# A residual stream kept channels by tokens, mean squares summed over partitions, and the embedding gate moved behind the next tokens' SU blocks

## The chip, the cores and the metric

The kernel runs on the eight cores of one Trainium2 chip. Each core computes two sequences of 4096 tokens with the same program; the cores exchange nothing. The time is the device time of the slowest core, in microseconds. A core has a matrix engine (TensorE, PE), a vector engine (VectorE, DVE), an activation engine (ScalarE, ACT), a general engine (GpSimd, POOL), a queue of its own for transfers (SyncE, SP), and 16 DMA engines.

## The reference, cut to what matters

A decoder block of depth 1 on x of shape (16, 4096, 1024):

```
h    = rms_norm(x, g_mixer)                 # mean square over 1024 channels
q, k, v, ret_gate, su, sv, sgu_gate, merge_ret, merge_sgu = split(h @ w_in)
ret  = unit_norm(retention(rotary(q), rotary(k), v)) * silu(ret_gate)
sgu  = gelu(su) * (ws_causal @ unit_norm(gelu(sv)) + bs) * silu(sgu_gate)
merged = sigmoid(merge_ret) * (ret @ w_ret_out) + sigmoid(merge_sgu) * (sgu @ w_sgu_out)
x1   = x + merged @ w_out
x2   = x1 + sigmoid(rms_norm(x1, g_ple) @ w_ple_gate) * (p @ w_ple_proj)
out  = rms_norm(x2, g_final)
```

Retention runs over chunks of 128 tokens with a state carried from chunk to chunk; the spatial mixing is within chunks of 128.

## The kernel before

A core takes its 8192 tokens in 16 stages of 512 tokens, four chunks of 128 each. The weights are 24 blocks of 1024 by 512; a ring of four slots holds them in bf16. In stage 0 each block comes in f32 and is cast by the transfer (`cast_load`, line 917, issued by GpSimd), and SyncE copies each from its slot to a scratch tensor `wsc` in bf16 (line 1034); a slot is free for its next block once its last matmul has run and the copy has landed. From stage 1 on SyncE loads the blocks from `wsc` (line 1041). The order of the work is written out by hand for each engine, and every handover is a semaphore: `bank_full` and `bank_evac` for the eight PSUM banks, taken in a fixed order (`psum_groups`), and others by name.

A projection group is eight matmuls of 128 by 128 by 512: `proj` (line 337) has tokens on the output's partitions, `projT` (line 345) channels. A stage runs on PE in this order: `qk`, `su` (in two halves), `sv`, `sg`, `qt`, `mix`, `v`, `rg`, then the retention chunks (`ret_s`, `ret_a`, `ret_t`) with the merge gates `mg` between them, the branch outputs `os` and `or`, `d` (times w_out, line 418) and the embedding gate `eg` and `ep` (lines 441 and 447).

x, the residual `Xr` and the result lie tokens by channels. So the mean squares are taken per token along the free axis by ScalarE (line 543), GpSimd makes the root of each (line 910), and the normalised tiles are turned by PE with transposes against an identity (line 351): `at` for h (eight per chunk, put behind four of the output groups by `AT_BEHIND`), `dt` for x1 and `pt` for p (ten per chunk, between the `d` groups), `qt` for the rotated q and k. `rt`, which turns the retention result, stays. VectorE multiplies the gain in while it evicts a transpose (`a_tr` line 653, `d_tr` line 807).

In `mix` (lines 481 to 483) each of eight groups begins with a bias matmul on 2 partitions (`ones2`, `browr`), followed by four on 128. `sv` is normalised by VectorE (lines 691 to 699) with a root by GpSimd in the middle; PE waits for all four `svn_done` ahead of `mix`. ScalarE evicts `sg` into two buffers of `Bp`, each freed by VectorE's product `gated` (line 705).

Of the kernel before, what the change touches and what calls it, by code (L numbers as in the profile page):

```python
# [7 lines left out]
F32 = mybir.dt.float32  # L8
# [19 lines left out]
B_QK, B_SU = (0, 2), (1, 3)  # L28
B_SV, B_SG, B_V, B_RG = 4, 6, 8, 10
# [3 lines left out]
C_DT, C_XI, C_ZF, C_GF, C_GMIX, C_GPLE, C_END = 0, 512, 1024, 1536, 2560, 2568, 2576  # L33
W_MASK, W_WST, W_END = 0, 128, 640

# [6 lines left out]
AT_BEHIND = (7, 10, 13, 15)  # L42
# [7 lines left out]
def psum_groups(nst):  # L50
# [10 lines left out]
    for c in range(NCH):  # L61
        take(("at", 0, c))
    for s in range(nst):
        for j in range(2):
            for c in range(NCH):
                take(("qk", s, c, j))
            for dt in range(4 * j, 4 * j + 4):
                take(("su", s, dt))
        for c in range(NCH):
            take(("sv", s, c, 0))  # L70
            take(("sv", s, c, 1))
        for dt in range(8):
            take(("sg", s, dt))
        for c in range(NCH):
            take(("qt", s, c))
        for dt in range(8):
            take(("mix", s, dt))
        for st in ("v", "rg"):
            for c in range(NCH):
                take((st, s, c, 0))  # L80
                if (st, c) == ("rg", NCH - 1):
                    take(("rs", s, 0))
                take((st, s, c, 1))
# [14 lines left out]
        for i, (br, dt) in enumerate(OUTP):  # L98
            if i == 3:
                take(("rt", s, NCH - 1))  # L100
            take(("o" + br, s, dt))
            if s + 1 < nst and i in AT_BEHIND:
                take(("at", s + 1, AT_BEHIND.index(i)))
        for kind, c in (("d", 0), ("d", 1), ("t", 0), ("d", 2), ("t", 1), ("d", 3), ("t", 2), ("e", 0),
                        ("t", 3), ("e", 1), ("e", 2), ("e", 3)):
            if kind == "d":
                take(("d", s, c, 0))
                take(("d", s, c, 1))
            elif kind == "t":
                take(("dt", s, c))  # L110
                take(("pt", s, c))
            else:
                for hf in range(2):
                    take(("eg", s, c, hf))
                    take(("ep", s, c, hf))
# [12 lines left out]

def block_last_group(s, b):

    if b < B_SV:
        return ("su", s, 2 * b + 1) if b % 2 else ("qk", s, 3, b // 2)
# [12 lines left out]
    if b < B_PG:  # L145
        return ("d", s, 3, b - B_WO)
    return ("eg", s, 3, b - B_PG)


def build_program(decay, nst=NST):  # L150
    nc = bass.Bass("TRN2", target_bir_lowering=False)

    x_d = nc.dram_tensor("x", [TOK, D], F32, kind="ExternalInput").ap()
    p_d = nc.dram_tensor("p", [TOK, PLE], F32, kind="ExternalInput").ap()
    wall_d = nc.dram_tensor("wall", [NBLK, 128, 8, 512], F32, kind="ExternalInput").ap()
    wpp_d = nc.dram_tensor("wpp", [128, 2, 1024], F32, kind="ExternalInput").ap()
    cpack_d = nc.dram_tensor("cpack", [128, C_END], F32, kind="ExternalInput").ap()
    wspack_d = nc.dram_tensor("wspack", [128, W_END], F32, kind="ExternalInput").ap()
    cstab_d = nc.dram_tensor("cstab", [8, 128, 3 * 4 * 64], F32, kind="ExternalInput").ap()
    ident_d = nc.dram_tensor("ident", [128, 128], F32, kind="ExternalInput").ap()  # L160
    bs2_d = nc.dram_tensor("bs2", [2, 512], F32, kind="ExternalInput").ap()
    out_d = nc.dram_tensor("out", [TOK, D], F32, kind="ExternalOutput").ap()
    wsc_d = nc.dram_tensor("wsc", [NBLK, 128, 8, 512], BF16, kind="Internal").ap()

    with ExitStack() as es:
# [8 lines left out]
        def sems(name, n):  # L174
            return [sem(f"{name}{i}") for i in range(n)]

        cpk = sb("cpk", [128, C_END], F32)
        ident = sb("identb", [128, 128], BF16)
        wsT = sb("wsT", [128, 512], BF16)
        ones2 = sb("ones2", [2, 128], BF16)  # L180
        browr = sb("browr", [2, 4, 512], BF16)
        mh = sb("mh", [128, 8], F32)
# [4 lines left out]
        Xr = sb("Xr", [128, 4, 1024], F32)  # L187
        Hp = sb("Hp", [128, 5, 1024], BF16)
        Bp = sb("Bp", [128, 2, 512], BF16)
        sigl = sb("sigl", [128, 8, 512], BF16)  # L190
        junk = sb("junk", [128, 1024], BF16)
# [11 lines left out]
        H1T = sb("h1T", [128, 3, 1024], BF16)  # L203
        Pb = sb("pb", [128, 3, 256], BF16)
        PT = sb("pT", [128, 3, 256], BF16)
        CS = sb("cs", [128, 2, 768], F32)
        st_a = sb("st_a", [128, 4, 2], F32)
        st_d = sb("st_d", [128, 4, 2], F32)
        st_e = sb("st_e", [128, 4, 2], F32)
# [7 lines left out]
        U = psum_table(nst)  # L217

# [4 lines left out]
        xr_in = sems("xr_in", 4)  # L223
        xr_out = sems("xr_out", 4)
        p_in = sems("p_in", 3)
        cs_in = sems("cs_in", 2)
# [3 lines left out]
        bs_in, id_in, ws_in, cpk_in, wpp_in = sem("bs_in"), sem("id_in"), sem("ws_in"), sem("cpk_in"), sem("wpp_in")  # L230
# [3 lines left out]
        a_h, sq_done = sem("a_h"), sem("sq_done")  # L234

        ms_done = sem("ms_done")
        a_rstd, d_rstd, e_rstd, sv_rstd, ret_rstd = (sem("a_rstd"), sem("d_rstd"), sem("e_rstd"), sem("sv_rstd"),
                                                     sem("ret_rstd"))
        kz_done, xadd_done, state_zero = sem("kz_done"), sem("xadd_done"), sem("state_zero")

        rope_done, sv_stats, sv_aggr, sv_eps, svn_done = (sem("rope_done"), sem("sv_stats"), sem("sv_aggr"),
                                                          sem("sv_eps"), sem("svn_done"))
        gated, state_done, rt_stats, rt_aggr, ret_eps, rgs_done = (sem("gated"), sem("state_done"), sem("rt_stats"),
                                                                   sem("rt_aggr"), sem("ret_eps"), sem("rgs_done"))
        gated_r, xo_done = sem("gated_r"), sem("xo_done")
# [9 lines left out]
        def bankof(*name):  # L255
            return bank[U[name][0]]

        def slot_in(s, b):

            k = b % NRING  # L260
            if s == 0:
                return ring_cast[k], 16 * (b // NRING + 1)
            return ring_in[k], 16 * ((s - 1) * (NBLK // NRING) + b // NRING + 1)

        def blk(b):
            return v3(ring[:, b % NRING], 8, 512)
# [4 lines left out]
        def sq(kind, s, c):  # L271

            first = 4 + 12 * s + (4 if s + 1 < nst else 0)
            return sq_done, {"a": c if s == 0 else 4 + 12 * (s - 1) + c, "d": first + c, "e": first + 4 + c}[kind] + 1

        def roped(s, c, j):

            return 8 * s + 4 * j + c + 1

        def cs4(s):  # L280
            return CS[:, s % 2].rearrange("p (t c f) -> p t c f", t=3, c=4, f=64)

# [5 lines left out]

        DTm = cpk[:, C_DT:C_XI]
        XIm = v3(cpk[:, C_XI:C_ZF], 4, 128)  # L290
        ZFm = cpk[:, C_ZF:C_GF]
        GFm = cpk[:, C_GF:C_GMIX]
        GMIX = cpk[:, C_GMIX:C_GPLE]
        GPLE = cpk[:, C_GPLE:C_END]
        bs2, hi2f, lo2f, hi2 = F2[0:2, 0, :], F2[0:2, 1, :], F2[0:2, 2, :], Bp[0:2, 0, :]
        wsp = Fp[:, 0, :]

        def hp_h(s, c):

# [847 lines left out]
```

## Time and profile before

| | us |
|---|---|
| two runs of the kernel, lowest and highest | 3151.16, 3242.54 |
| their median | 3196.85 |
| the profiled execution | 3150.05 |
| its span on the slowest core (core 6; the others 3139.8 to 3144.6) | 3148.4 |
| TensorE busy | 3034.8 (96%) |
| VectorE busy | 1812.3 (58%) |
| ScalarE busy | 1023.7 (33%) |
| GpSimd busy | 589.5 (19%) |
| mean granted TensorE clock of that core | 0.985 |

The profile is of one execution. Times on engines count instructions at work; waits are idle time, put down to the semaphore that came last. The chain that ended last follows the work back from the last instruction, at each step to what released it. A granted clock of 1.00 is 2.4 GHz, and 0.50 is 1.2 GHz. Successive instructions of one engine overlap a little, so a group of them takes less than its number times the duration of one.

### The profile page before, as it was taken

What the parts mean: (1) busy time and instruction counts of PE and PEld (TensorE: products, weight loads), DVE (VectorE), ACT (ScalarE), POOL (GpSimd) and SP (SyncE); (2) the same over time, 40 slices, a digit from 0 to 9 for tenths busy, and PEclk for the clock granted to TensorE, in tenths of its full rate; (3) what the DMA queues carried; (4) which work ended last, traced back from release to release, by engine and by line L of the source; (5) the groups of instructions that cost most, each with busy time, mean ns of one, the idle gap of its engine ahead of it and who ended that gap; (6) DMA issues with size and microseconds to landing.
All of it is one profiled execution on the core that took longest, in us unless ns stands there. A gap on an engine that the chain in (4) does not pass through costs nothing.

```text
span 3148.4 us, 50434 instructions; the slowest of 8 cores (3139.8 to 3148.4 us)
## 1 busy us (share of the span) xinstructions
PE 3034.8 (96%) x16081; PEld 1485.9 (47%) x16384; DVE 1812.3 (58%) x3718; ACT 1023.7 (33%) x1584; POOL 589.5 (19%) x868
## 2 busy tenths in 40 slices
PE   4888999999999999999999999999999999999997
PEld 2343454545445454454544445454454544445453
DVE  3355475564646657476565656657476464656655
ACT  1222333323333333333423333333333423323331
POOL 1113022130211303012130211302112130211302
PEclk9989999999999999999999999999999999999999
DMA  8998444544545445454554445445454554445433
GB/s 206 209 230 239 150 167 161 183 173 166 176 149 195 175 159 185 143 187 161 182 175 166 159 166 195 167 151 194 142 195 161 182 175 164 155 159 201 169 122 123
DMA packets 98753, 544.47 MB, mean 173 GB/s; under 512 B 11074, under 2 KB 19266, under 8 KB 46148
## 3 DMA queue, kind: packets, MB, share of 16 engines
q1 hardware_dynamic: 76324, 477.74, 42.6%
q0 software_dynamic: 22176, 63.48, 9.4%
q8 instruction: 144, 2.36, 0.3%
q14 instruction: 109, 0.89, 0.1%
HBM read 512.37 MB, written 58.72 MB: 181 GB/s over the span
## 4 chain that ended last, share of the span: by engine, by line
PE 92%; DMA 6%; issue 1%; DVE 1%; POOL 0%; SPq 0%; ACT 0%; DVEq 0%; POOLq 0%; ACTq 0%
PE bank L345 40%; PE bank L337 27%; PE bank L441 7%; PE bank L418 7%; PE bank L351 4%; DMA ring<-wall 2%; PE bank L447 2%; DMA Xr<-x 1%; PE bank L483 1%; DMA cpk<-cpack 1%; PE bank L481 1%; DMA wsc<-ring 1%; PE bank L375 1%; PE bank L376 1%; PE bank L384 1%
## 5 line engine op out<-in xcount | busy, mean ns | idle before, releaser
L337 PE MATMUL bank<-ring,hT 128*128 128x512 bf16 x4000 | 908.6, 385 | 12.6 <-DMA ring<-wall 6.0
L345 PE MATMUL bank<-hT,ring 128*128 128x512 bf16 x4000 | 890.3, 379 | 6.1 <-issue 0.2
L337 PEld LDWEIGHTS bank<-ring,hT 128*128 128x128 bf16 x4096 | 403.9, 99 | 498.2 <-issue 34.3
L345 PEld LDWEIGHTS bank<-hT,ring 128*128 128x128 bf16 x4096 | 398.5, 98 | 470.1 <-issue 1.4
L543 ACT ACTIVATE junk<-Xr 128x1024 bf16<-128x1024 f32 x128 | 134.9, 1054 | 543.6 <-DVE Xr L799 460.9
L978 POOL TENSOR_TENSOR st_rs<-st_rs,mh 128x4 f32<-128x4 f32 x64 | 64.8, 1013 | 1158.8 <-DVE st_rs L748 1158.8
L718 DVE TENSOR_TENSOR Bp<-bank,cpk 128x512 bf16<-128x512 f32 x64 | 43.9, 686 | 406.4 <-PE bank L361 406.4
L441 PE MATMUL bank<-ring,h1T 128*128 128x512 bf16 x992 | 241.2, 381 | 1.7
L418 PE MATMUL bank<-ring,mergedT 128*128 128x512 bf16 x993 | 230.6, 382 | 9.0 <-DMA ring<-wall 6.5
L345 PE MATMUL bank<-retT,ring 128*128 128x512 bf16 x1023 | 238.2, 381 | 0.1
L345 PE MATMUL bank<-gu,ring 128*128 128x512 bf16 x977 | 234.7, 380 | 2.5
L351 PE MATMUL bank<-identb,Hp 128*128 128x128 bf16 x2048 | 150.2, 221 | 56.5 <-ACT Hp L555 54.2
L351 PEld LDWEIGHTS bank<-identb,Hp 128*128 128x128 bf16 x2048 | 131.3, 98 | 99.4 <-issue 62.3
L938 POOL TENSOR_TENSOR Xr<-Xr,F 128x512 f32<-128x512 f32 x128 | 161.0, 1271 | 61.8 <-DVE F L819 61.0
L575 ACT ACTIVATE vbuf<-bank 128x512 bf16<-128x512 f32 x128 | 76.4, 597 | 276.6 <-PE bank L337 276.6
L418 PEld LDWEIGHTS bank<-ring,mergedT 128*128 128x128 bf16 x1024 | 97.7, 98 | 123.6 <-issue 20.6
L691 DVE BATCH_NORM_STATS2 sv<-Fp 128x6 f32<-128x512 f32 x128 | 85.8, 689 | 119.2 <-ACT Fp L575 119.2
L345 PEld LDWEIGHTS bank<-retT,ring 128*128 128x128 bf16 x1024 | 99.3, 98 | 114.7 <-issue 1.7
L441 PEld LDWEIGHTS bank<-ring,h1T 128*128 128x128 bf16 x1024 | 99.1, 98 | 114.6 <-issue 1.9
L345 PEld LDWEIGHTS bank<-gu,ring 128*128 128x128 bf16 x1024 | 99.1, 98 | 114.1 <-issue 1.3
L824 DVE SCALAR_TENSOR_TENSOR Xr<-Xr,st_e,cpk 128x1024 f32<-128x1024 f32 x64 | 82.1, 1283 | 119.7 <-POOL st_e L910 119.7
L575 ACT ACTIVATE gu<-bank 128x512 bf16<-128x512 f32 x128 | 74.7, 597 | 231.6 <-PE bank L345 231.4
(85 smaller groups left out, 3386.5 us busy)
## 6 DMA issues: line engine op xcount, KB each, us to landing
ring<-wsc SPq DMA_DIRECT2D x360, 1024.0 KB, 6.0
Fp<-x SPq DMA_DIRECT2D x64, 512.0 KB, 10.5
Xr<-x SPq DMA_DIRECT2D x64, 512.0 KB, 8.6
out<-Xr POOLq DMA_DIRECT2D x64, 512.0 KB, 5.2
ring<-wall POOLq DMA_DIRECT2D x24, 1024.0 KB, 17.6
wsc<-ring SPq DMA_DIRECT2D x24, 1024.0 KB, 17.1
cs<-cstab SPq DMA_DIRECT2D x16, 384.0 KB, 8.1
pb<-p POOLq DMA_DIRECT2D x64, 64.0 KB, 3.5
```

Source lines behind the costliest of these rows:

```text
L337: ins = h.matmul(o, lhsT=hv[:, kt, chunk(c)], rhs=w[:, kt, :], start=(kt == 0), stop=(kt == 7))
L345: ins = h.matmul(o, lhsT=w[:, kt, chunk(m)], rhs=src[:, kt, :], start=(kt == 0), stop=(kt == 7))
L351: ins = h.transpose(out=pb[:, chunk(k)], in_=src[:, chunk(k)], identity=ident[:])
L418: ins = h.matmul(o, lhsT=mergedT[:, kt, chunk(c)], rhs=w[:, kt, :], start=(i == 0), stop=(i == 7))
L441: ins = h.matmul(o, lhsT=h1[:, kt, :], rhs=w[:, kt, :], start=(kt == 0), stop=(kt == 7))
L447: ins = h.matmul(o, lhsT=pt[:, k2, :], rhs=wpp[:, k2, half(hf)], start=(k2 == 0), stop=(k2 == 1))
L543: h.activation(out=junk[:], in_=src, func=AF.Square, accum_out=st[:, 0:1]).then_inc(sq_done, 1)
L575: h.activation(out=out, in_=bank[k][:], func=func).then_inc(bank_evac[k], 1)
L691: h.bn_stats(out=sv12[:, c, hf * 6:(hf + 1) * 6], in_=Fp[:, c, half(hf)]).then_inc(sv_stats, 1)
L824: h.scalar_tensor_tensor(out=Xr[:, c], in0=Xr[:, c], scalar=st_e[:, c, 1:2], in1=GFm, op0=ALU.mult, op1=ALU.mult).then_inc(xo_done, 1)
L938: h.tensor_tensor(out=Xr[:, c, half(hf)], in0=Xr[:, c, half(hf)], in1=F2[:, i % 4], op=ALU.add).then_inc(xadd_done, 1)
L978: h.tensor_tensor(out=st_rs[:, c, 4:8], in0=st_rs[:, c, 0:4], in1=mh[:, 0:4], op=ALU.pow).then_inc(ret_rstd, 1)
```

## The change

The host turns x and p before the launch and turns the result back, so that x, `Xr`, h, x1, the gate stage and the result lie channels by tokens in the kernel.

- Mean squares are then sums over partitions: ScalarE squares each of eight pieces of 128 channels by 512 tokens (`square`), VectorE adds them up in bf16 (`add_square`), one PE matmul with a 128 by 128 matrix of 1/1024 sums over partitions and spreads the result to all of them (`mean_square`), ScalarE makes the root as Exp(-0.5 Ln) of it (`root`), and VectorE multiplies piece, gain and root in one pass (`h_piece`, `h1_piece`, `out_piece`). There are three of these norms a stage: `na`, `nd`, `nf`.
- The transposes `at`, `dt` and `pt` go. q is projected channels by tokens and rotated there, with halves of 64 partitions swapped (`q_mul`), so only k is still transposed (`kt`, 16 instead of 32).
- `d` and the gate use `projT`'s orientation. The gate stage of s runs in stage s + 1 behind both `su` blocks, with its two weight blocks at that place in the stream (`weight_stream`); `su` comes first in a stage, then the gate, q, k, `nf`, `sv`.
- `sv`, `v` and `rg` run half by half instead of chunk by chunk, so that a weight block is finished before the next begins.
- `mix` has its bias on 128 partitions, of which 126 are zero.
- A block is copied to `wsc` in stage 0, 1, 2 or 3 (`COPY_AT`), and is loaded in f32 with a cast up to that stage: 24, 20, 16 and 8 blocks in stages 0 to 3. `cpk` is smaller and loaded later, and the first casts wait for the first x.

```diff
-B_QK, B_SU = (0, 2), (1, 3)
-B_SV, B_SG, B_V, B_RG = 4, 6, 8, 10
+B_SU0, B_SU1, B_Q, B_K, B_SV, B_SG, B_V, B_RG = 0, 1, 2, 3, 4, 6, 8, 10
+COPY_AT = [(3, 2, 1, 2, 0, 3)[b % 6] for b in range(NBLK)]
...
+            def mean_square(kind, s):
+                q = norm(kind, s)
+                o = claim("n" + kind, s)
+                h.wait_ge(acc_done, added(q, 7))
+                done(h.matmul(o, lhsT=mean[:], rhs=ACC[:, q % 2, :], start=True, stop=True), "n" + kind, s)
...
+            for s in range(nst):
+                hv = hTv(s)
+                for m in range(8):
+                    su(s, m)
+                    if s > 0 and m == 1:
+                        mean_square("d", s - 1)
+                if s > 0:
+                    for m in range(8):
+                        e_st(s - 1, m)
+                for hd in range(4):
+                    projT(("q", s, hd), hv, s, B_Q, hd)
+                for c in range(NCH):
+                    proj(("k", s, c), s, c, B_K)
+                if s > 0:
+                    mean_square("f", s - 1)
...
-                    h.matmul(o, lhsT=ones2[0:2, :], rhs=browr[0:2, g, :], start=True, stop=False)
+                    h.matmul(v3(o, 4, 128), lhsT=ones[:], rhs=brow[:, chunk(g)].unsqueeze(1).to_broadcast([128, 4, 128]), start=True,
+                             stop=False)
...
+                        if s + 1 < nst and (c, hf) == (1, 0):
+                            mean_square("a", s + 1)
...
+            def root(kind, s):
+                h.wait_ge(*full("n" + kind, s))
+                h.activation(out=bank[k][:], in_=bank[k][:], func=AF.Ln, bias=eps[:]).then_inc(ln_done, 1)
+                h.wait_ge(ln_done, q + 1)
...
+                h.activation(out=RR[:, q % 2, :], in_=bank[k][:], func=AF.Exp, scale=-0.5).then_inc(bank_evac[k], 1)
...
+                for hf in range(2):
+                    for c in range(NCH):
                         evict(("v", s, c, hf), vbuf[:, c, half(hf)], AF.Copy)
+                        if nxt:
+                            a_sq(s + 1, 4 * hf + c)
+                if nxt:
+                    root("a", s + 1)
...
+                if s > 0:
+                    add_square("d", s - 1, 7)
+                    root("d", s - 1)
+                    for m in range(8):
+                        h1_piece(s - 1, m)
+                    for m in range(8):
+                        ple(s - 1, m)
+                        if m >= 3:
+                            add_square("f", s - 1, m - 2)
+                q_mul(s, 0)
+                for hd in range(1, 4):
+                    q_mul(s, hd)
+                    q_add(s, hd - 1)
+                    if s > 0 and hd < 3:
+                        add_square("f", s - 1, 5 + hd)
+                q_add(s, 3)
...
+                if s > 0:
+                    root("f", s - 1)
+                    for m in range(8):
+                        out_piece(s - 1, m)
                 for c in range(NCH):
-                    sv(s, c)
+                    sv_st(s, c, 0)
+                for hd in range(4):
+                    q_xi(s, hd)
+                for c in range(NCH):
+                    sv_st(s, c, 1)
+                    sv_norm(s, c)
                 for dt in range(8):
                     sg(s, dt)
-                for c in range(NCH):
-                    qk_tr(s, c)
                 for dt in range(8):
                     mix(s, dt)
+                if nxt:
+                    for m in range(1, 8):
+                        add_square("a", s + 1, m)
+                    root("a", s + 1)
+                    for m in range(8):
+                        h_piece(s + 1, m)
...
+            h.wait_ge(x_in[1], 16)
+            load(0)
+            h.wait_ge(x_in[3], 16)
+            for i in range(1, NRING):
+                load(i)
...
+                behind(s, B_SV)
                 for c in range(NCH):
+                    sv_root(s, c)
+                behind(s, B_SV + 1)
```

`behind` on GpSimd issues the cast load four places further on in the stream, and `turn` on SyncE the copy of a block or the bf16 load four places on; both wait for the last group of the block that leaves the slot. On ScalarE `root("d")` stands ahead of the `su` evictions, `root("f")` between the gate and the `sv` evictions, and two evictions of k's transposes (`k_t`) behind the `sg` evictions.

## Rows read from the trace of the kernel before

**Rows 1.** The page: the span, busy time of the engines, chain by engine
```profile
span 3148.4 us, 50434 instructions; the slowest of 8 cores (3139.8 to 3148.4 us)
...
PE 3034.8 (96%) x16081; PEld 1485.9 (47%) x16384; DVE 1812.3 (58%) x3718; ACT 1023.7 (33%) x1584; POOL 589.5 (19%) x868
...
PE 92%; DMA 6%; issue 1%; DVE 1%; POOL 0%; SPq 0%; ACT 0%; DVEq 0%; POOLq 0%; ACTq 0%
```

**Rows 2.** Windows: stage 0, 1 and 3: length, busy, PEclk, DMA share, GB/s
```profile
0.00:287.00 287.00, 209.19 (x1038) 99.87 (x1058) 116.92 (x237) 70.17 (x107) 48.19 (x83) 0.92 0.97 219
286.87:478.50 191.63, 190.38 (x1006) 93.12 (x1024) 112.83 (x232) 63.94 (x100) 35.68 (x53) 0.98 0.49 169
...
670.08:858.73 188.65, 187.52 (x1007) 92.19 (x1024) 112.82 (x232) 63.96 (x100) 35.72 (x53) 1.00 0.49 172
```

**Rows 3.** Waits of PE: total us, times, longest; first and tenth of 11
```profile
PE bank L351 <- ACT Hp L555: 54.2, 2, 44.7
...
PE bank L418 <- DVE mergedT L791: 0.3, 1, 0.3
```

**Rows 4.** DMA, 0 to 290 us: packets, MB, engines' share; issues to landing
```profile
q0 software_dynamic: 4464, 26.51, 58.6%
q1 hardware_dynamic: 6213, 37.19, 37.8%
...
ring<-wall POOLq DMA_DIRECT2D x24, 1024.0 KB, 17.6
```

**Rows 5.** Chain in stage 0: start us, us, what
```profile
8.06 39.79 DMA cpk<-cpack
```

**Rows 6.** Chain in stage 1
```profile
342.29 1.79 PE bank L351 x32
344.07 0.32 PE bank L481
344.39 0.33 PE bank L483 x4
...
441.23 3.45 PE bank L345 x16
...
456.27 0.56 PE bank L351 x10
```

**Rows 7.** Windows of 5 us at the end of `mix` in stage 1
```profile
341.87:346.87 5.00, 5.00 (x55) 3.23 (x53) 3.79 (x7) 0.60 (x1) 0.00 (x0) 1.00 0.66 213
346.87:351.87 5.00, 4.78 (x24) 2.23 (x25) 5.00 (x10) 0.00 (x0) 0.00 (x0) 0.59 0.00 2
```

**Rows 8.** Groups by line: count, busy, mean ns, idle before
```profile
L672 DVE TENSOR_TENSOR Fp<-bank,cs 128x512 f32<-128x512 f32 x128 | 87.6, 685 | 27.9 <-PE bank L337 27.9
...
L824 DVE SCALAR_TENSOR_TENSOR Xr<-Xr,st_e,cpk 128x1024 f32<-128x1024 f32 x64 | 82.1, 1283 | 119.7 <-POOL st_e L910 119.7
...
L575 ACT ACTIVATE rg<-bank 128x512 bf16<-128x512 f32 x128 | 76.4, 597 | 155.2 <-PE bank L337 155.2
...
L580 ACT ACTIVATE retT<-bank 128x1024 bf16<-128x1024 bf16 x64 | 65.5, 1024 | 146.1 <-PE bank L351 146.1
...
L575 ACT ACT_TABLE_LOAD x47 | 60.3, 1283 | 82.9 <-PE bank L345 82.9
...
L705 DVE TENSOR_TENSOR gu<-gu,Bp 128x512 bf16<-128x512 bf16 x128 | 54.4, 425 | 125.7 <-ACT Bp L575 123.3
...
L673 DVE TENSOR_TENSOR Fp<-bank,cs 128x256 f32<-128x256 f32 x128 | 53.0, 414 | 0.0
...
L483 PEld LDWEIGHTS bank<-wsT,vbuf 128*128 128x128 bf16 x512 | 30.0, 100 | 30.9 <-issue 30.9
```

**Rows 9.** Timeline of VectorE in `sv` of stage 2: start us, us, what
```profile
513.41 1.28 DVE L691 BATCH_NORM_STATS2 sv<-Fp 128x6 f32<-128x512 f32 x2
...
516.79 1.35 DVE L691 BATCH_NORM_STATS2 sv<-Fp 128x6 f32<-128x512 f32 x2
```

**Rows 10.** Timeline of PE: its last matmuls
```profile
3129.97 0.59 PE L447 MATMUL bank<-wppb,pT 128*128 128x512 bf16 x2
```

More of the change, by code:

```diff
@@ L101, in psum_groups @@
             take(("o" + br, s, dt))
[L102 to L115, printed above, removed]
+        for m in range(8):
+            take(("d", s, m))
+    take(("nd", nst - 1))
+    for m in range(8):
+        take(("eg", nst - 1, m))
+        take(("ep", nst - 1, m))
+    take(("nf", nst - 1))
     return out
@@ L637, in _ @@
[L637 to L643 removed]
+                for m in range(8):
+                    d_sq(s, m)
+            root("d", nst - 1)
+            for m in range(8):
+                gate(nst - 1, m)
+                if m >= 1:
+                    f_sq(nst - 1, m - 1)
+            f_sq(nst - 1, 7)
+            root("f", nst - 1)
@@ L826, in _ @@
+            h.wait_ge(gpk_in, 16)
+            for m in range(1, 8):
+                add_square("a", 0, m)
+            root("a", 0)
+            for m in range(8):
+                h_piece(0, m)
             h.wait_ge(ws_in, 16)
@@ L951, in _, with load, behind @@
-            h.wait_ge(const_pool, 2)
-            for c in range(NCH):
-                rstd(st_a[:, c], "a", 0, c, a_rstd)
-            h.wait_ge(cpk_in, 16)
-            for s in range(nst):
-                nxt = s + 1 < nst
-                release(s, 2)
-                if s > 0:
+            def load(i):
+                s, b = STREAM[i]
+                h.dma_start(out=v3(ring[:, i % NRING], 8, 512), in_=wall_d[b, :, :, :]).then_inc(ring_cast[i % NRING], 16)
+            def behind(s, b):
+                i = POS[(s, b)] + NRING
+                if i < len(STREAM) and as_f32(*STREAM[i]):
+                    h.wait_ge(*full(*block_last_group(s, b)))
+                    if s == COPY_AT[b]:
+                        h.wait_ge(wsc_out[b], 16)
+                    load(i)
@@ L985, in _ @@
[L985 to L999 removed]
+                for b in range(B_SG, B_MR0):
+                    behind(s, b)
@@ new lines, in _ @@
+                load_p(s)
+                if s == 0:
+                    h.dma_start(out=wpp[:], in_=wpp_d[:, :, :]).then_inc(wpp_in, 16)
+                for c in range(NCH):
+                    ret_root(s, c)
+                    behind(s, B_MR0 + c)
+                for b in range(B_SO1, B_PG):
+                    behind(s, b)
+            s = nst - 1
+            for m in range(8):
+                x2_piece(s, m)
+            for hf in range(2):
+                store(s, hf)
+            for hf in range(2):
+                h.wait_ge(xr_out[hf], 16 * nst)
```

948 lines of the change are left out of this document (474 added, 474 removed).

## The prediction

> **What bounds the kernel now.** The page comes first: TensorE (PE) is busy 96% of the span and holds 92% of the chain that ended last [rows 1]. So a stage costs what PE has to run, plus PE's own waits. The list of PE's waits, sorted, has 11 lines: at its head 54.2 us for two transposes in stage 0, last but one 0.3 us for a merge [rows 3]. The table by stage shows two regimes [rows 2]. Up to 287 us the DMA engines are busy 0.97 of the time and PE 209 of 287 us; afterwards the DMA share is 0.49 and PE runs through. Stage 1 takes 191.63 us at a mean clock of 0.98, stage 3 takes 188.65 us at 1.00, with the same instructions and full PE: the difference is clock alone. A clean stage is therefore 188.65 us.
>
> The span splits as 286.87 (stage 0) + 2843.7 (stages 1 to 15, to the end of the last matmul at 3129.97 + 0.59 [rows 10]) + 17.8 (tail). Fifteen clean stages, the last without 32 transposes for a successor (1.8 us), are 2828; the other 15.7 us are clock. The profiled run took 3150.05 us, 1.65 beside the span. The median shown, 3196.85, lies between two runs of 3151.16 and 3242.54; the sum below is made against 3150. A difference of 2%, about what a measurement of this kernel can tell from no change, puts the borders at 3087 and 3213.
>
> **Transposes and mean squares on PE.** Per stage 32 transposes each for `at` and `dt`, 8 for `pt` and 16 of the 32 for `qt` go. 32 take 1.79 us and ten 0.56 [rows 6], so 0.056 each: 88 x 0.056 = 4.9 us less. Three matmuls of 512 columns come in; 16 of them take 3.45 us [rows 6], so 0.216 each: 0.65 more. The projections only swap operands and keep count and columns. Nothing covers this, as PE is the chain: -4.3 us a stage.
>
> **The bias matmul.** `mix` alternates one matmul on 2 rows (0.32 us) and four on 128 (0.33 us), eight times: 5.2 us [rows 6]. Columns alone would need 0.216 + 4 x 0.056 = 0.44, or 3.5 us. The weight load of L483 stands idle 30.9 us before 128 of its loads, 0.24 each, for "issue" alone [rows 8]: it does not run under the 2-row matmul, while other pairs of full height do run at the columns' price. With `ones` and `brow` on 128 rows I expect 3.5 us: -1.7 a stage. The bounds are 0 and -1.7; I take the second, as every full-height pair has that pitch. The Trainium skill (TensorE: Matmul & The Clock Gate, Why this matters for your kernels) states that a single matmul on few rows takes the same time as one on 128. By that rule the row's 0.32 would be 0.22 already, widening would gain nothing, and the sum would be 25 us higher, about 3075; the trace disagrees on the pair.
>
> A clean stage is then 188.65 - 4.3 - 1.7 = 182.7 us.
>
> **The clock.** In stage 1 the granted clock is 1.00 up to 346.87 and 0.59 in the next 5 us, the end of `mix` and the start of `v`, though PE was busy for all 5.00 us before [rows 7]. So not idle time but what runs in `mix` precedes the fall to 1.2 GHz. That stretch shrinks and has no 2-row matmuls any more, so I count 0 for stages 1 to 15 instead of 15.7. Bounds: 0, and a fall in every stage like that of stage 1, 191.63 - 188.65 = 3.0 us each (45 in all).
>
> **Norms and the delayed gate, against PE's clockwork.** Times now run from the first `su` matmul; a group of eight matmuls takes 1.73 us, the eight `su` groups 13.8. The last `x1` piece, its square and its addition need three handovers (0.69 + 0.6 + 0.43 [rows 8] and some 0.4), done at 2.1; PE asks for them at 3.45, behind two `su` groups. If that cover went, everything on PE would queue behind the one matmul. On ScalarE `root` (a table load of 1.28 and two passes of 0.6 [rows 8]; a second load if Ln and Exp do not share a table) is done at 6.6 to 7.9, and the `su` evictions queue behind it; PE needs its first bank back at 12.3. VectorE's eight `h1` pieces cost 0.64 each (a 1024-wide one is 1.28 [rows 8]; passes of 0.69 follow one another at 0.60 [rows 9]) and end at 12 to 13; the gate starts at 14.0. Gate groups take 2.16 each, to 31.3. So the stall of the old order is hidden by the `su` blocks: 0 to 1 us, taken as 0. The merge loses its `at` transposes as cover: the last `or` needs two passes, 1.65 us with their handover, and `d` asks for it after seven matmuls, 1.5 us: +0.3 with a wake-up.
>
> **Where VectorE gets tight.** From 33 us on it has, in order: four `q_mul` (three passes of 0.60, as two halves of 64 partitions cost their 512 columns: 1.8) and additions (0.60), two square additions (0.34 back to back), `k` (0.60, two halves that follow at 0.33 from 0.41 [rows 8], and 0.60, as its rope takes now), to 51; eight `out_piece` to 56; four statistics and four `q_xi` to 61; four `sv_norm`. The last of these take 3.38 us from pair to pair with two statistics [rows 9], so 2.8 with one: end at 72. PE wants `svn_done` at 73.9: a margin of about 2 us. The `sg` products queue behind it, ScalarE's `sg` evictions behind these (two buffers), the `kt` eviction behind those (1.0 each, as L580 [rows 8]), and `mix` 6 and 7 need the `kt` banks: they are free at 77.2 and 78.2, PE wants them at 76.7 and 77.2. So +1.2 us. Taken together +1.5 a stage; bounds +0.3 (only the merge) and +5 (VectorE 3 to 4 us later). The square of the next `x` and its `h` pieces end at 104 to 105, the first retention scores come at 105; no stall taken.
>
> **Stage 0 and the weights.** Casting loads used 58.6% of 16 engines over 290 us for 26.51 MB, the plain queue 37.8% for 37.19 MB [rows 4]: 6.4 and 2.95 us per MB, so 6.7 us per cast block and 3.1 per bf16 load or copy. That sum, 280 of 290 us, is why stage 0 is so long. Now `x` goes first, the casts wait for it on GpSimd, and `cpk`, which was the 39.8 us at the head of the chain [rows 5], is needed only for `q_xi`. 2.1 MB of `x` need 6.2 us plus issue and first landing: 12; square, sum, root and eight pieces (0.6 + 0.4 + 0.4 + 2.5 + 4.8, and handovers) make about 22; the first cast, issued at 8, must land too (17.6 in a crowd [rows 4]): PE starts at 24 instead of 49. Only 4 blocks are copied in stage 0 instead of 24. Until `su` of stage 1: 23 casts 154, 3 copies 9, `x` twice and `Xr` 19, tables 9, `wpp` and `p` 5: 196 us of DMA against 24 + 165 on PE (182.7 less the gate's 17.3). I add 12 for waits and 7 for clock (the row up to 287 us shows 0.92, 23 us, with far longer waits): 208.
>
> The price comes later: 20 casts in stage 1, 16 in stage 2, 8 in stage 3, with 4, 8 and 8 copies. With 7.2 MB of other traffic (21 us) this is 180, 178 and 149 us against 182.7: nearly full twice. GpSimd issues the cast behind SV+1 only after four `sv_root`, 12 us late, together with the `x` loads. ScalarE's squares wait for `x`, with the `v` evictions behind them. I take 25 us of waits and 3 of clock; bounds for all DMA waits 10 (lost gates only) and 80 (15% on stages 0 to 2).
>
> **The end.** The last gate has no `su` cover: the chain from `x1` to the eighth `h1` piece is about 10.5 us less a group of 1.7, with clock some 12. After the last matmul: gate product, addition, square, root 2.9, eight pieces 4.9, a store of 1 MB (7): 19.7 against 17.8.
>
> **Sum.** 208 + 15 x (182.7 + 1.5) + 28 + 12 + 17.3 + 19.7 = 3048, with 1.65 beside the span 3050 us, 3.2% under 3150.
>
> **Rivals.**
> 1. The first four stages are DMA-bound in earnest: 80 to 120 us of waits instead of 37, and as much clock as stage 0 loses now (23 instead of 10): 3106 to 3146, no change to be told. For it: 0.97 busy in stage 0 now; 180 of 183 us in stage 1. Against: 24 copies in one stage become 4 to 8.
> 2. The clock falls in every stage, as `mix` now waits for banks: +45, 3095.
> 3. The other side, slower: VectorE does not reach `svn_done` in time. If half-height passes and f32 pieces cost double (8 x 0.6 + 8 x 0.6 = 9.6, less the 2 us of margin), every stage loses 7.6 more and PE's clock falls in the gap (3.0): +159, 3209. It ends over 3150 from 6.7 us a stage on. Against: the listed rows are of the same operand kinds.
> 4. The widened bias row does nothing: 3075.
> 5. No waits at all beyond stage 0's work: 3050 - 37 - 15 = 2998.
>
> **How the numbers follow.** Forecast (3015 to 3085) 0.52, with rival 4 inside; rival 5: 0.10; rival 2: 0.10; rival 1: 0.16; rival 3: 0.12. Below 3087 lie the forecast, rival 5 and parts of rivals 1 and 2 at their mild ends: 0.72. Within 2%: 0.22. Over 3213: 0.06, the upper half of rival 3. The range 3000 to 3130 leaves out rival 3, the end of rival 1 and the lower part of 5.
>
> **What would show it.** Right: first matmul of `su` near 24 us; stage 1 starting near 208; later stages of 183 to 185 us at clock 1.00; `mix` pairs of 0.44. Wrong: PE waits on DVE `vbuf` or on ACT `qkT` above 2 us a stage; PE waits on `ring<-wall` above 40 us in all; a clock under 1.00 behind each `mix`; a pair still at 0.65.

## The result, and the profile after

The changed kernel takes 3126.9 us (median), the kernel before 3148.7 beside it on the same chip; the ratio is 0.9927, 95% interval 0.9915 to 0.9939. So the change gains 0.7%, and not the 3.2% of the forecast. This ratio, like those below, leaves out executions in which one die ran over 1% longer than the other at a lower granted clock. The profiled execution took 3125.91 us with a span of 3124.4, which is 76 us more than the sum's 3048.

The page of the changed kernel, to set against [rows 1]: span, busy time, and the chain by engine.

```profile
span 3124.4 us, 48022 instructions; the slowest of 8 cores (3109.0 to 3124.4 us)
...
PE 2966.1 (95%) x15024; PEld 1418.9 (45%) x15024; DVE 1924.3 (62%) x3990; ACT 1152.8 (37%) x1742; POOL 428.8 (14%) x451
...
PE 74%; DVE 10%; DMA 7%; issue 5%; ACT 1%; POOL 1%; DVEq 0%; SPq 0%; ACTq 0%; POOLq 0%
```

PE has 69 us less to do, and yet PE's share of the chain fell from 92% to 74%. VectorE, 1% before, now holds 10%, though it is busy for only 62% of the span. The work left PE, and PE now waits for somebody.

The list of PE's waits shows for whom (its head, and the eighth line; it answers to [rows 3], where no wait in a steady stage was over 0.3 us):

```profile
PE bank L504 <- ACT Bp L590: 56.9, 30, 9.9
PE bank L370 <- DVE ACC L688: 20.3, 3, 13.9
PE bank L352 <- DMA ring<-wall: 11.2, 5, 6.7
...
PE bank L446 <- DVE mergedT L885: 4.9, 16, 0.3
```

Line 504 is the bias matmul that opens each `mix` group. It waits for a bank that ScalarE frees by evicting `sg` (line 590). The windows by stage show where the time goes (columns as in [rows 2]; stages 0 to 4):

```profile
0.00:218.40 218.40, 173.20 (x858) 82.22 (x859) 111.39 (x236) 61.19 (x95) 29.60 (x51) 0.95 0.94 177
218.40:409.10 190.70, 183.78 (x940) 87.74 (x939) 119.92 (x249) 72.08 (x110) 34.95 (x43) 1.00 0.93 199
409.10:607.20 198.10, 186.69 (x940) 88.34 (x939) 119.99 (x249) 72.24 (x110) 32.30 (x38) 0.97 0.86 209
607.20:803.80 196.60, 185.36 (x941) 88.00 (x940) 120.00 (x249) 72.22 (x110) 28.01 (x30) 0.98 0.72 209
803.80:991.60 187.80, 184.62 (x940) 88.66 (x939) 120.01 (x249) 72.38 (x109) 24.77 (x24) 0.99 0.55 180
```

Stage 0 ends at 218 (forecast 208). The steady stages, 4 to 14, take 188.7 on average, where 184.2 was forecast. Against the sum, on this core: stage 0 +10.4; stages 1 to 3 +4.8 (585.4 against 552.6 + 28); the eleven steady stages +49.8; from the start of stage 15 to the end +11.5, of which some 4.5 are again its `mix`. Two thirds of the miss are one term, repeated in every stage from 1 to 15.

Here it is in stage 4, whose first `su` matmul is at 803.76. The timeline of PE from `mix` on:

```profile
880.54 0.51 PE L504 MATMUL bank<-brow,ones 128*128 128x512 bf16 x1 [2.77 <-ACT Bp L590]
...
881.27 0.63 PE L504 MATMUL bank<-brow,ones 128*128 128x512 bf16 x1
...
884.61 0.39 PE L507 MATMUL bank<-wsT,vbuf 128*128 128x128 bf16 x4
884.83 0.38 PE L504 MATMUL bank<-brow,ones 128*128 128x512 bf16 x1
```

PE is ready at 877.77 and starts at 880.54, 2.77 us late. Then four pairs (a bias matmul and the four behind it) run at half clock, the first in 0.73 us and the others in 0.85, before a pair takes 0.44 (884.39 to 884.83). `mix` ends at 885.97; from 877.8 it would have ended at 881.3. So 4.7 us are lost, and the rest of the stage is nearly as forecast.

It is not the clock that costs these 4.7 us. In stage 10 the same wait is followed by no pair at half clock:

```profile
2014.79 0.38 PE L504 MATMUL bank<-brow,ones 128*128 128x512 bf16 x1 [2.77 <-ACT Bp L590]
...
2015.28 0.38 PE L504 MATMUL bank<-brow,ones 128*128 128x512 bf16 x1
...
2016.06 0.38 PE L504 MATMUL bank<-brow,ones 128*128 128x512 bf16 x1 [0.19 <-ACT Bp L590]
```

There each pair waits for its bank instead: pairs take 0.49 and 0.79 in turn, and `mix` takes 5.31 us from its first matmul on, against 5.43 in stage 4. Nine of the eleven steady stages have half-clock pairs in `mix`, yet it takes 5.3 to 5.6 us in all but two of the eleven (8 and 11: six such pairs, 6.32).

The timeline of VectorE in stage 4 tells why PE waits:

```profile
837.05 0.69 DVE L729 TENSOR_TENSOR Fp<-bank,cs 128x512 f32<-128x512 f32 x1 [0.38 <-PE bank L362]
837.76 0.69 DVE L730 TENSOR_TENSOR Fp<-bank,cs 64x512 f32<-64x512 f32 x1
838.46 0.68 DVE L731 TENSOR_TENSOR Fp<-bank,cs 64x512 f32<-64x512 f32 x1
...
856.09 7.20 DVE L712 SCALAR_TENSOR_TENSOR Xr<-Xr,gpk,RR 128x512 f32<-128x512 f32 x8
...
878.51 0.81 DVE L784 TENSOR_SCALAR vbuf<-Fp,st_sv 128x1024 bf16<-128x1024 f32 x1 [0.80 <-POOL st_sv L1016]
...
880.50 0.42 DVE L790 TENSOR_TENSOR gu<-gu,Bp 128x512 bf16<-128x512 bf16 x1 [0.51 <-ACT Bp L590]
```

The columns are start, duration, engine, line and operation, and in brackets the idle time before it. VectorE starts `q_mul` at 33.3 us of the stage, as assumed, but its last sv norm (line 784) ends at 75.6, not 72. Only then do the `sg` products (line 790) run, and each frees one buffer for ScalarE's next eviction, which frees one bank for `mix`. One such round trip takes 0.62 to 0.65 us, and that is the pace of the pairs in stage 10.

### The profile page after: what moved, and what is told of

The parts are those of the page before. It is cut to its first block, busy times and chain, and to the rows that moved or that the text cites. A ratio compares the mean times of both kernels' runs of the same rounds, so it can differ in the third digit from the quotient of the medians.

```text
span 3124.4 us, 48022 instructions; the slowest of 8 cores (3109.0 to 3124.4 us)
## 1 busy us (share of the span) xinstructions
PE 2966.1 (95%) x15024; PEld 1418.9 (45%) x15024; DVE 1924.3 (62%) x3990; ACT 1152.8 (37%) x1742; POOL 428.8 (14%) x451
## 4 chain that ended last, share of the span: by engine, by line
PE 74%; DVE 10%; DMA 7%; issue 5%; ACT 1%; POOL 1%; DVEq 0%; SPq 0%; ACTq 0%; POOLq 0%
PE bank L362 31%; PE bank L352 16%; PE bank L459 7%; PE bank L387 7%; PE bank L446 6%; DMA wsc<-ring 2%; DMA ring<-wall 2%; PE bank L468 2%; DVE sv L773 2%; PE bank L375 1%; DMA ring<-wsc 1%; DVE Xr L712 1%; DVE Fp L730 1%; POOL st_sv L1016 1%; PE bank L413 1%
## 5 line engine op out<-in xcount | busy, mean ns | idle before, releaser
L352 PE MATMUL bank<-ring,hT 128*128 128x512 bf16 x3584 | 791.5, 380 | 19.5 <-DMA ring<-wall 11.2
L362 PE MATMUL bank<-hT,ring 128*128 128x512 bf16 x3584 | 790.9, 379 | 2.5 <-DMA ring<-wall 2.4
L352 PEld LDWEIGHTS bank<-ring,hT 128*128 128x128 bf16 x3584 | 349.9, 98 | 439.7 <-issue 28.6
L362 PEld LDWEIGHTS bank<-hT,ring 128*128 128x128 bf16 x3584 | 348.3, 98 | 413.3 <-issue 6.1
L557 ACT ACTIVATE SQ<-Xr 128x512 bf16<-128x512 f32 x256 | 161.4, 630 | 598.8 <-DVE Xr L892 516.9
L459 PE MATMUL bank<-hT,ring 128*128 128x512 bf16 x1024 | 245.4, 381 | 5.3 <-DVE hT L706 4.8
L387 PE MATMUL bank<-hT,ring 128*128 128x512 bf16 x1024 | 227.6, 381 | 6.2 <-DMA ring<-wall 6.2
L446 PE MATMUL bank<-mergedT,ring 128*128 128x512 bf16 x1024 | 226.2, 379 | 4.9 <-DVE mergedT L885 4.9
L719 DVE TENSOR_TENSOR F<-bank,F 128x512 f32<-128x512 f32 x128 | 88.5, 691 | 205.9 <-ACT F L590 205.9
L688 DVE TENSOR_TENSOR ACC<-ACC,SQ 128x512 bf16<-128x512 bf16 x288 | 121.6, 422 | 130.6 <-ACT SQ L557 129.9
L459 PEld LDWEIGHTS bank<-hT,ring 128*128 128x128 bf16 x1024 | 100.5, 98 | 129.6 <-issue 10.4
L387 PEld LDWEIGHTS bank<-hT,ring 128*128 128x128 bf16 x1024 | 100.6, 98 | 128.4 <-issue 8.8
L446 PEld LDWEIGHTS bank<-mergedT,ring 128*128 128x128 bf16 x1024 | 100.1, 98 | 128.4 <-issue 12.3
L590 ACT ACTIVATE Bp<-bank 128x512 bf16<-128x512 f32 x128 | 70.2, 595 | 218.3 <-DVE gu L790 217.6
```

The lines of the kernel that those rows point to most:

```text
L352: ins = h.matmul(o, lhsT=hv[:, kt, chunk(c)], rhs=w[:, kt, :], start=(kt == 0), stop=(kt == 7))
L362: ins = h.matmul(o, lhsT=w[:, kt, chunk(m)], rhs=src[:, kt, :], start=(kt == 0), stop=(kt == 7))
L387: ins = h.matmul(o, lhsT=w[:, kt, chunk(m % 4)], rhs=hTv(s)[:, kt, :], start=(kt == 0), stop=(kt == 7))
L446: ins = h.matmul(o, lhsT=w[:, kt, chunk(m % 4)], rhs=mergedT[:, kt, :], start=(i == 0), stop=(i == 7))
L459: ins = h.matmul(o, lhsT=w[:, kt, chunk(m % 4)], rhs=h1[:, kt, :], start=(kt == 0), stop=(kt == 7))
L557: h.activation(out=SQ[:, n % 4, :], in_=src, func=AF.Square).then_inc(sq_done, 1)
```

## The experiments

**The result passes behind mix.** VectorE has gaps behind `mix` (it waits 1.3 us between the additions there). The eight `out_piece` go into them; the store and the load of `Xr` follow in their queues.

```diff
-                if s > 0:
-                    root("f", s - 1)
-                    for m in range(8):
-                        out_piece(s - 1, m)
                 for c in range(NCH):
                     sv_st(s, c, 0)
...
                 for dt in range(8):
                     mix(s, dt)
-                if nxt:
-                    for m in range(1, 8):
-                        add_square("a", s + 1, m)
+                if s > 0:
+                    root("f", s - 1)
+                for m in range(8):
+                    if nxt and m >= 1:
+                        add_square("a", s + 1, m)
+                    if s > 0:
+                        out_piece(s - 1, m)
```

> The eight passes that finish the previous stage's result move on VectorE from ahead of the sv statistics to behind the mix products, one between two additions each; the store and the load that hang on them move down their queues likewise. Theory A (VectorE's queue ahead of the last sv norm is too long, and that alone costs each stage its 4 to 5 us): the last sv norm of stage 4 ends 68.5 us after its first su matmul instead of 75.6, PE waits for no bank at mix, pairs take 0.44 us, stages 183 to 184 us, total about 3050 (3040 to 3065). Theory B (the clock falls at mix whatever waits there): the wait of 2.8 us goes but pairs still take 0.85 at first, stages near 186, total about 3085. Theory C (the passes are only late somewhere else: the next h pieces, the retention scores): a new PE wait behind mix, stages 187 to 189, total 3110 to 3126.

Measured: 3050 to 3053 us, ratio to the kernel before 0.9684 (0.9642 to 0.9727). Its page, PE's waits from stage 4 to 14, VectorE's last sv norm and PE's `mix` in stage 4 (which starts at 794.02):

```profile
span 3051.4 us, 47734 instructions; the slowest of 8 cores (3036.3 to 3051.4 us)
...
PE 87%; DMA 6%; DVE 3%; issue 2%; POOL 0%; ACT 0%; SPq 0%; DVEq 0%; POOLq 0%; ACTq 0%
```

```profile
PE bank L446 <- DVE mergedT L885: 3.4, 11, 0.3
PE bank L413 <- ACT rg L590: 3.2, 3, 1.1
PE bank L362 <- DVE Hp L853: 2.1, 3, 1.0
PE bank L375 <- DVE Hp L853: 0.6, 2, 0.3
```

```profile
861.65 0.81 DVE L784 TENSOR_SCALAR vbuf<-Fp,st_sv 128x1024 bf16<-128x1024 f32 x1 [0.80 <-POOL st_sv L1017]
```

```profile
867.86 0.38 PE L504 MATMUL bank<-brow,ones 128*128 128x512 bf16 x1
868.08 0.39 PE L507 MATMUL bank<-wsT,vbuf 128*128 128x128 bf16 x4
868.30 0.38 PE L504 MATMUL bank<-brow,ones 128*128 128x512 bf16 x1
```

The sv norm ends at 68.4, the wait at `mix` is gone from all steady stages, a pair takes 0.44 from the first on, and stages take 182.8 to 184.4, 183.45 on average. Theory A, to the number; B and C fall. Eight passes on an engine that is idle 38% of the span cost 5.3 us in each stage (188.72 less 183.45) by where they stood. Stages 6 and 10, in which no pair of the changed kernel ran at half clock, gain 5.1 and 4.7 of this, so the clock holds little of it.

That the total, too, is the forecast's is in part luck. On this core stage 0 ends 5 us later than forecast and the end takes 6 us longer, while the steady stages are 0.75 us shorter than the sum had them, as the mix region no longer needs its 1.2.

**GpSimd's kz later.** Line 712 took 7.20 us for eight where the forecast had 4.9. While it ran, GpSimd made its `kz` products.

```diff
-                if s == 0:
-                    h.wait_ge(cpk_in, 16)
...
-                for c in range(NCH):
-                    h.wait_ge(k_roped, 4 * s + c + 1)
-                    h.tensor_tensor(out=kz[:, c, :], in0=hp_k(c), in1=ZFm, op=ALU.mult).then_inc(kz_done, 1)
                 if s > 0:
                     for hf in range(2):
                         store(s - 1, hf)
...
+                h.wait_ge(*full("mix", s, 7))
+                if s == 0:
+                    h.wait_ge(cpk_in, 16)
...
+                for c in range(NCH):
+                    h.wait_ge(k_roped, 4 * s + c + 1)
+                    h.tensor_tensor(out=kz[:, c, :], in0=hp_k(c), in1=ZFm, op=ALU.mult).then_inc(kz_done, 1)
```

> GpSimd's four kz products, which run while VectorE makes the result passes, wait until the last mix matmul; nothing else moves. Theory A1 (kz and the result passes slow each other): the eight result passes take 5.4 us instead of 7.2, the last sv norm ends 1.8 earlier, stages about 186.8 instead of 188.6, total about 3098. Theory A2 (the passes are slow in this place for another reason: ScalarE's evictions of sv, the store, their operands): still 7.2 us, total 3126 within 5.

Measured: 3098.2 us, ratio 0.9838 (0.9803 to 0.9872). In this kernel's stage 4 (from 799.47) VectorE's passes and last sv norm are:

```profile
851.80 5.39 DVE L712 SCALAR_TENSOR_TENSOR Xr<-Xr,gpk,RR 128x512 f32<-128x512 f32 x8
...
872.42 0.81 DVE L784 TENSOR_SCALAR vbuf<-Fp,st_sv 128x1024 bf16<-128x1024 f32 x1 [0.80 <-POOL st_sv L1016]
```

Theory A1, and again to the number: 1.8 us earlier on VectorE, 1.96 less a stage (186.76), 28.7 less in all. In the changed kernel the narrow timeline around 857 shows where it went:

```profile
856.09 3.23 DVE L712 SCALAR_TENSOR_TENSOR Xr<-Xr,gpk,RR 128x512 f32<-128x512 f32 x2
```

```profile
855.71 3.06 POOL L1055 TENSOR_TENSOR kz<-Hp,cpk 128x512 bf16<-128x512 bf16 x2 [0.70 <-DVE Hp L769]
```

Two of the eight passes take 1.65 us each, those under `kz`; the other six follow at 0.66. It is so in all 15 stages: 30 of the 128 passes took 1.64 to 1.66 us, the others 0.74 to 0.75. The two `kz` grow as well, to 1.49 and 1.61 us from 1.16, the time of the two products made before them. So the engines take turns. Under those two earlier products VectorE ran passes with one operand in PSUM, and they kept their 0.41 us:

```profile
851.99 1.16 POOL L1055 TENSOR_TENSOR kz<-Hp,cpk 128x512 bf16<-128x512 bf16 x1 [14.18 <-DVE Hp L769]
```

```profile
852.36 0.41 DVE L762 TENSOR_TENSOR Fp<-bank,cs 128x256 f32<-128x256 f32 x1
```

The Trainium skill (SBUF — State Buffer, SBUF: two separate sides) says that a VectorE operation with two SBUF inputs and a GpSimd operation that reads SBUF hold one port pair in turn, whole instruction by whole instruction. By that rule a pass that comes second loses up to a whole `kz`, and the trace agrees: 1.65 us where a pass alone takes 0.74.

With the two runs, the term has a curve: last sv norm at 75.6, 73.8 and 68.4 us of the stage; stages of 188.7, 186.8 and 183.5. In its second point `mix` in stage 4 keeps its full clock behind a wait of 0.97 us, and still takes 5.43.

**The bias on 2 rows again,** in the kernel with the passes moved.

```diff
-                    h.matmul(v3(o, 4, 128), lhsT=ones[:], rhs=brow[:, chunk(g)].unsqueeze(1).to_broadcast([128, 4, 128]), start=True,
+                    h.matmul(v3(o, 4, 128), lhsT=ones[0:2, :], rhs=brow[0:2, chunk(g)].unsqueeze(1).to_broadcast([2, 4, 128]), start=True,
```

> The kernel with the result passes moved, and the bias matmul again on 2 rows. By the forecast's term (the next weight load does not run under a matmul on 2 rows): pairs at 0.65 us instead of 0.44, 1.7 us a stage, 27 us over the kernel with the passes moved alone. By the rival that widening does nothing: 0. If the 2-row matmuls also bring the clock falls of the kernel before: 27 and some 15 to 45 more, with a granted clock under 1.00 behind mix.

Measured: 3098.4 us, ratio 0.983 (0.9797 to 0.9862), 46 us over the same kernel with 128 rows. Steady stages 186.6 instead of 183.5. A pair in stage 12, early and late in `mix`:

```profile
2357.30 0.40 PE L507 MATMUL bank<-wsT,vbuf 128*128 128x128 bf16 x4
2357.63 0.38 PE L504 MATMUL bank<-brow,ones 2*128 2x512 bf16 x1
2357.94 0.40 PE L507 MATMUL bank<-wsT,vbuf 128*128 128x128 bf16 x4
...
2360.42 0.60 PE L504 MATMUL bank<-brow,ones 2*128 2x512 bf16 x1
...
2361.50 0.60 PE L504 MATMUL bank<-brow,ones 2*128 2x512 bf16 x1
```

and the windows of 5 us there:

```profile
2356.00:2361.00 5.00, 5.00 (x40) 2.38 (x38) 4.11 (x7) 2.04 (x3) 0.00 (x0) 0.88 0.66 262
2361.00:2366.00 5.00, 4.78 (x18) 2.16 (x19) 2.33 (x4) 0.00 (x0) 0.00 (x0) 0.50 0.00 0
```

A pair takes 0.65 again (2357.30 to 2357.94), 1.7 us a stage. The groups of PE's weight loads show why, with 2 rows and with 128 (the last column is the idle time before them):

```profile
L507 PEld LDWEIGHTS bank<-wsT,vbuf 128*128 128x128 bf16 x512 | 31.7, 103 | 33.2 <-issue 33.2
```

```profile
L507 PEld LDWEIGHTS bank<-wsT,vbuf 128*128 128x128 bf16 x512 | 40.8, 101 | 16.2 <-issue 1.9
```

In stage 12 the load behind the bias matmul starts 0.31 us after that matmul's own start with 2 rows, and 0.001 us after it with 128: it runs under the full-height matmul alone. The clock falls late in `mix` with PE busy throughout, as in [rows 7]; no steady stage of the kernel with 128 rows has such a fall. The stages show both parts: without a fall they are 1.6 to 1.7 us longer than with 128 rows, with one 3.3 to 4.8, 3.1 on average. So widening the bias paid twice, by 27 us and by about 19.

**Stage 0: the constants, then the roots.** VectorE waits 22.4 us in stage 0 for the load of the mix constants, ahead of `q_mul`. One run moves that work behind the q ropes (`q_add(s, 3)`).

> Only stage 0 changes: VectorE makes the mix constants behind the q ropes instead of ahead of them, so that its wait for their load (22.4 us) no longer holds up q, k, sv and mix. Theory D (VectorE's late q is what made stage 0 ten us longer than forecast): PE's 9.9 us wait at mix goes, stage 1 starts at 207 to 211 instead of 218.4, total about 3117. Theory E (the weights' transfers are the bound of stage 0 anyway): waits for ring from wall grow by as much, stage 1 starts at 215 to 218, total 3123 to 3127.

Measured: 3120 to 3122 us, ratio 0.9904 (0.9871 to 0.9937), some 5 of the 9 us; the interval overlaps the changed kernel's, so this gain is not shown. The start of stage 1 differs by 11 to 12 us between the cores of one execution, so its mean over the eight is what can be compared: 209.1 against 213.0. But the kernel with the passes moved, whose constants stand where they were, has 209.1 too. PE's wait at `mix` was still 8.0, now behind GpSimd's queue, where the sv root stood behind a wait for a copy (timelines of GpSimd and of VectorE):

```profile
77.09 0.59 POOL L994 DMA_DIRECT2D ring<-wall  x1 [14.10 <-DMA wsc<-ring]
77.70 0.59 POOL L1017 TENSOR_TENSOR st_sv<-st_sv,mh 128x1 f32<-128x1 f32 x1
```

```profile
78.40 0.81 DVE L784 TENSOR_SCALAR vbuf<-Fp,st_sv 128x1024 bf16<-128x1024 f32 x1 [11.59 <-POOL st_sv L1017]
```

The next run, on the kernel with the passes moved, takes both away: constants late, and in stage 0 the four roots ahead of that wait.

```diff
-                behind(s, B_SV)
+                if s > 0:
+                    behind(s, B_SV)
                 for c in range(NCH):
                     sv_root(s, c)
+                if s == 0:
+                    behind(s, B_SV)
```

> Result passes and mix constants both moved, and in stage 0 alone GpSimd computes the four sv roots before it waits for the copy of block SV (the roots stood behind that wait: VectorE waited 11.6 us for the first of them with the constants moved alone). Theory F (GpSimd's queue, not the constants and not the transfers, is what holds mix in stage 0): PE's wait of 7.7 to 8 us for Bp at mix in stage 0 goes, stage 1 starts at 203 to 207 instead of 213 to 215, total 3040 to 3046. Theory E (the transfers are the bound of stage 0): waits for ring from wall grow by as much, stage 1 starts at 211 to 215, total 3048 to 3054.

Measured: ratio 0.968 (0.9652 to 0.9708), the same as with the passes moved alone. PE's wait at `mix` in stage 0 is gone. The mean start of stage 1, 212.4 against 209.1, decides nothing, as four cores of this execution (0, 1, 6, 7) had a granted clock of 0.87 in stage 0 and the others 0.97 to 0.98 (cores 6 and 3; clock, DMA share and GB/s come last):

```profile
21.00:219.00 198.00, 188.50 (x841) 86.05 (x856) 102.17 (x223) 54.95 (x84) 25.61 (x37) 0.87 0.94 182
```

```profile
21.00:219.00 198.00, 185.68 (x931) 87.42 (x931) 108.12 (x233) 64.74 (x98) 27.12 (x40) 0.97 1.00 195
```

On cores 2 to 5 a wait at `mix` of 8.5 us went, and PE's waits for blocks from `wall` grew from 8.6 to 15.3 (means over the four); they start stage 1 at 205.3, where they did at 209.1. In the next run, which has the same stage 0, the four cores of the higher mean clock wait 18.2 for `wall` and gain 0.7. So most of the wait came back in another place, which is theory E in the main; a gain of up to 4 us is neither shown nor excluded. The DMA engines are busy 0.94 of stage 0 in the changed kernel.

**All copies in stage 0,** as before the change, with the passes moved (`COPY_AT` all 0).

> The kernel with the result passes moved, and all 24 blocks copied back in stage 0 as in the kernel before the change, instead of 4, 4, 8 and 8 over the first four stages. By the forecast's DMA sums (3.1 us for a copy): stage 0 grows by 20 copies, 62 us, to some 275, and stages 1 to 3 lose their waits for weights (31 us over a clean stage in all): 3053 + 62 - 31 = 3084. If the stage is not bound by the transfers: stage 0 grows by less than 20 us and the total falls to 3035 to 3045.

Measured: 3087.7 us, ratio 0.973 (0.9674 to 0.9785). Stage 1 starts at 260.1 on the mean (+51, not +62), stage 4 at 817.5 against 785.0. So spreading the copies is worth some 32 us at the start of stage 4 (28 without the two cores of lower mean clock, 0.978), near the forecast's sum; between the ratios of the two kernels, 0.973 and 0.9684, the intervals overlap.

**The last store** in four parts on SyncE's queue (the added lines stand at the end of its program), on the kernel with constants and roots moved.

```diff
-            for hf in range(2):
-                store(s, hf)
...
+            for m in range(0, 8, 2):
+                h.wait_ge(xo_done, 8 * (nst - 1) + m + 2)
+                h.dma_start(out=out_d[nst - 1, :, m:m + 2, :], in_=Xr[:, m:m + 2, :]).then_inc(last_out, 16)
```

> The kernel before this one in the list, with the last stage's store made in four parts of two channel blocks on SyncE's queue instead of two parts on GpSimd's. In the changed kernel 14 us lie between the last store's issue and the end of the span, against the 7 of the forecast. If the size of the last store and its queue make that time: 4 to 8 us less in all. If it is a fixed end of the program: at most 2 us less.

Measured: ratio 0.9651 (0.961 to 0.9693), 8.5 us less in the medians. The stretch from the start of stage 15 to the end of the span, which holds nothing else that was changed, shrinks more: from 239.6 to 240.7 us on the eight cores to 227.7 to 229.4, some 11.6. The span ends 2.7 us behind the last issue (3058.7; the issues run from 3051.70 for 4.31 us), where it was 13.4 in the changed kernel with two stores on GpSimd's queue. In the changed kernel's last windows the DMA share and GB/s are the last two columns:

```profile
3112.00:3114.00 2.00, 0.00 (x0) 0.00 (x0) 0.00 (x0) 0.00 (x0) 0.00 (x0) 0.50 0.99 410
3114.00:3116.00 2.00, 0.00 (x0) 0.00 (x0) 0.00 (x0) 0.00 (x0) 0.00 (x0) 0.50 0.12 49
3116.00:3118.00 2.00, 0.00 (x0) 0.00 (x0) 0.00 (x0) 0.00 (x0) 0.00 (x0) 0.50 0.00 0
```

The bytes are out by 3116 and the span ends at 3124.4. Whether the queue or the number of parts ends this dead time was not separated.

**Together.** Passes moved and the store on SyncE:

> The kernel with the result passes moved, and the last store made in four parts on SyncE's queue; the constants and the roots stay where the change put them. From the two runs that it joins: 3052 less 8 to 11, about 3042 (3036 to 3056), a ratio near 0.965. If the shorter end was luck of those cores: 3050 to 3056, 0.968.

Measured: 3039.3 us (six runs, 3036 to 3062), ratio 0.967 (0.9592 to 0.9747). This is faster than both kernels, by 3.3%, and by 2.6% (0.967 over 0.9927).

> The same kernel, with the 24 blocks copied back 8 each in stages 0, 1 and 2, instead of 4, 4, 8 and 8 over four stages: 48 casting loads instead of 68. By the forecast's DMA sums (6.7 us for a casting load, 3.1 for a plain load or copy): stage 0 grows by 4 copies, 12 us, stages 1 to 3 take 178, 150 and 110 us of transfers and fall to their clean 183 from 191, 198 and 192 on the slowest core: 3042 + 12 - 25 = 3029. If what stages 1 to 3 lose are waits in the issuing queues and not the transfers' sum: 3042 to 3056.

Measured: ratio 0.9653 (0.9614 to 0.9691), no difference to be told from the one above. On the slowest cores of the two, stages 2 and 3 fall to 183.0 each from 197.4 and 193.2, as expected, but stage 0 grows by 6 and stage 1 by 16.5, to 206.8, where the sum of transfers (178) promised a clean stage. So that sum fails for a stage with 16 casting loads and 8 copies. GpSimd's queue stood 47.4 us in that stage before casting loads whose slot still waited for its copy to land, which a sum of transfers leaves out; that this made the 16.5 us was not tested.

## Why the prediction was wrong

Its base was right. With VectorE's late work out of the way, stages take 183.45 on average where 182.7 + 0.3 was forecast. The bias pair at 0.44 and the merge's 0.3 (16 times, by the list of waits) are measured as predicted; the transposes' 4.3 us were not measured by themselves, but the length of the stage fits them to within 0.5 us. The gate starts 14.0 us into the stage, as counted, with no stall in the steady stages. The Trainium skill (TensorE: Matmul & The Clock Gate, Why this matters for your kernels) states that a single matmul on few rows takes the time of a full one. The profile agrees for the bias matmul by itself, 0.38 us on 2 rows as on 128, but its pair with the four behind it measured 0.65 against 0.44, so the rival that was built on that rule, no gain from widening, falls.

**The step that failed** is "Where VectorE gets tight". It put the mix region at +1.2 us a stage, and that measured 5.3 (188.72 less 183.45). The mechanism, VectorE late for `svn_done`, was in the prediction as rival 3, but the forecast chose the low end. Its signs named waits on `vbuf` and `qkT`; the wait came one handover further on, for the banks behind `Bp`. Three errors stacked up in VectorE's queue:

- "Three passes of 0.60": the three passes, two of them on 64 partitions, follow at 0.70, not at 0.60, and `k` ended at 52.4 instead of 51.
- "Eight `out_piece` to 56": 7.2 us instead of 4.9, because of `kz`. No row of before had the two engines in such a pair: all 64 passes of line 824 took 1.28 or 1.29.
- Behind the last norm hang eight `sg` products, and each needs a round trip with ScalarE of some 0.62 us. The prediction let only `mix` 6 and 7 wait for their banks; in the trace the first waits as well, and the others come at that pace. So what is lost follows the norm almost one to one once the margin is gone: 3.6 us late cost 4.1 more than counted.

The upper bound stated for this, "+5 (VectorE 3 to 4 us later)", was nearly the truth: 5.6 with the merge, at a norm 3.6 us late. Rival 3's price, 10.6 a stage, was twice the measured one, as f32 pieces and halves did not double.

**The clock.** "I count 0": the clock did fall in the changed kernel, as three to six `mix` pairs ran at 1.2 GHz behind PE's wait in nine of the eleven steady stages, but mostly inside waits for banks, so it cost little. Once the wait was gone, the granted clock was 1.00 from stage 4 to 14. In the kernel with kz later its only fall in a steady stage stood behind the longest wait, 2.37 us in stage 8.

**Stage 0,** 208: 213.0 on the mean and 218.4 on the slowest core. The suspected waits of VectorE and GpSimd were real; taken away, most of them came back as waits for transfers. **Stages 1 to 3,** 28 us: 19 over steady stages in the changed kernel, but 31 over clean ones once `mix` was quick.

**The end,** 19.7: 27.6. The norm and the passes came within a microsecond; the store's "7" was 14, of which over 8 showed no transfer.

## What to carry to other kernels

An engine that is idle 38% of the time can still set the pace: sum its queue between two points of a stage, and put work that nobody awaits behind the point at which others wait for it. Where the margin in such a sum is smaller than the uncertainty of its terms, take the bad bound as the forecast and look for two engines that will run there side by side for the first time. And try the cheap reordering before judging the change: here eight passes made 27 to 34 us later in the stage were worth three times the change itself.

## What the runs showed of the hardware

VectorE's passes with two SBUF operands and GpSimd's products take turns: 1.65 us instead of 0.74 for the pass, up to 1.61 instead of 1.16 for the product, while passes with an operand in PSUM kept their time. The rope's passes on 64 partitions, which also move data between the halves, follow each other at 0.70 us, where full passes follow at 0.60; height and move were not separated. A weight load does not run under a matmul on 2 rows: 0.31 us after its start instead of 0.001, a pair of 0.65 instead of 0.44. The clock fell to 1.2 GHz with PE busy for 5.00 of 5 us where `mix` had 2-row matmuls, and in no steady stage without them and without a wait. With two 1 MB stores on GpSimd's queue the span ended over 8 us after the bytes had moved; with four smaller ones on SyncE's queue 2.7 us after the last issue.
